# Delta-rule mixer of a Trainium2 kernel: the state loop with paired products, and other places for the decay sums, the key tokens and the second first level

## Chip, cores and metric

One core of one Trainium2 chip. The metric is the device time of one execution in microseconds, as the median of repeated runs.

## What is computed

Two stacks of layers run one after the other on 256 tokens of width 1024. The first has two layers with gated feed-forward blocks, one recurrent block and one attention block; the second has four layers: delta rule, short convolution, sparse attention, delta rule, each between two feed-forward blocks. The change touches the delta-rule mixer alone, which runs twice (turns `u` = 0 and 1), with 8 heads of 128 by 128 and chunks of 64 tokens, so 4 chunks:

```python
gc = jnp.cumsum(g, axis=-1)                       # per chunk: the decay sums
decay = jnp.exp(jnp.where(causal, gc[..., :, None] - gc[..., None, :], -jnp.inf))
A = jnp.where(strict, jnp.einsum('bhncd,bhned->bhnce', k_beta, k) * decay, 0.0)
u = triangular_solve(eye + A, v * beta[..., None])
w = triangular_solve(eye + A, k_beta * jnp.exp(gc)[..., None])
def step(state, inp):                             # once per chunk
    qd, kd, u_c, w_c, a_c, gl = inp
    v_new = u_c - w_c @ state
    o = qd @ state + a_c @ v_new
    state = state * gl + kd.T @ v_new
    return state, o
# then: rmsnorm(o) * silu(gate), and a projection
```

## The kernel before

Each engine has its own program (`pe_`, `act_`, `dve_`, `pool_`, `sp_`), in an order written out by hand, and semaphores tie them. An engine that waits holds up all that stands behind the wait on it.

Weights come in slabs of 1 MB through a ring of three: SyncE loads `raw`, ScalarE copies it to `w_hi` (L106), VectorE subtracts to `w_lo` (L114), and TensorE multiplies three times (L130 to L135). A load starts when VectorE has split the slab three before it. All matrices in the projections are in this split form; the rest of the mixer multiplies plain float32 numbers, where one matrix product shows as two records.

The mixer's steps are: `qa` (2 projection steps), `ab` (1, narrow), `qb` (10), `gate` (4), then the levels, then the state loop, then `w_out`. After every step each engine runs what `beside_qkv(s)` (s = 2 to 11) or `beside_gate(s)` (s = 0 to 3) puts there:

- every step to s = 9: TensorE sums the squares of queries and keys of an earlier step (L1645, 8 records);
- s = 2: gate inputs are transposed. s = 3 on ScalarE and s = 4 on VectorE: a softplus by hand, which ends in `g` (L1917);
- s = 5: TensorE waits for `g` and forms its sums over chunks (L1653, L1654). s = 6: VectorE reads them into `cum` and `kds` (L1920, L1921), and TensorE waits for that and transposes `cum` (L1657). s = 7: ScalarE reads the transposed sums and takes exponentials (L1814 to L1816);
- s = 9: TensorE turns the keys to token form in banks 4 to 7 (L1630), s = 10: ScalarE copies them (L1821), s = 11: TensorE waits for that and spreads the decay sums over banks 4 and 5 (L1669);
- gate s = 0: the values are turned (L1630), s = 1: products of keys with keys and queries (L1687). VectorE reads the four gate steps (`read_gate`, L1963) with `first_level(0)` (L1949 to L1959) after the second and `first_level(1)` after the fourth.

The levels invert the triangular matrices by doubling: TensorE's L1703, ScalarE's copies L1847 and L1852, VectorE's L1979 and L1981. ScalarE takes the gate's silu (L1844) ahead of its first copy. Then L1733 makes `u`, which ScalarE copies (L1858), and L1740 makes `wT`, which VectorE copies (L1988) behind two weight splits.

The state loop has 4 chunks x. Per chunk there are four groups of 8 products, two half-groups (b) of 4 heads each, on TensorE in this order: `w` by state (L1752) to banks 4 and 5, `q` by state (L1758) to banks 2 and 3, `kd` by the new values (L1770) to banks 0 and 1, and `AQ` by the new values (L1780) to banks 6 and 7. The tokens of a chunk lie on half of the 128 partitions: even chunks on rows 0 to 63, odd ones on rows 64 to 127. VectorE takes the new values (L1995) and the new state (L2003, L2006); ScalarE scales the old state (L1864) and what comes from `q` (L1872). For each pair of chunks t the outputs are added (L2015 to L2018), squared (L1880), summed (L2024), rooted (L1884) and applied to the gate (L2035); GpSimd multiplies gate and output (L1571). Behind the last of it `pe_to_operand` (L1066) transposes the result, ScalarE and VectorE split it, and `w_out` begins.

Of the kernel before, what the change touches and what calls it, by code (L numbers as in the profile page):

```python
# [12 lines left out]
P = 128  # L13
# [1045 lines left out]
def pe_to_operand(c, pe, st, src, ready, count):  # L1059

    m = st.operand
    pe.wait_ge(c.sem(ready), count)
    for g in range(KD // 2):
        for k in (2 * g, 2 * g + 1):
# [299 lines left out]
def pe_fa(c, pe, st):  # L1364
# [4 lines left out]
    pe_to_operand(c, pe, st, v.o, "head_out_read", st.heads + PAIRS)  # L1369
# [48 lines left out]
def gdn_views(c):  # L1418
# [19 lines left out]
    class V:  # L1438
# [15 lines left out]
        o2 = arena(c, 2048, P, G_MATS, G_DIM)  # L1454
        state = c.xn[:, 0, :].rearrange("p (h d) -> p h d", h=G_HEADS)
        decayed = c.xn[:, 1, :].rearrange("p (h d) -> p h d", h=G_HEADS)
# [63 lines left out]
def pool_gdn(c, pool, st):  # L1520
# [8 lines left out]
    pool.wait_ge(c.sem("gdn_tokens_read"), 2 * u + 1)  # L1529
# [10 lines left out]
    pool.wait_ge(c.sem("gdn_tokens_read"), 2 * u + 2)  # L1540
# [25 lines left out]
    for t in range(TOKS):  # L1566
        pool.wait_ge(c.sem("gdn_og"), 6 * u + t + 1)
        pool.wait_ge(c.sem("gdn_o"), 2 * u + t + 1)
        for b in range(2):
            gate = v.gate[:, t, 512 * b:512 * (b + 1)].rearrange("p (h d) -> p h d", h=4)  # L1570
            g.tensor_tensor(out=gate, in0=gate, in1=v.o[:, tile_of(b, t), :], op=ALU.mult).then_inc(c.sem("gdn_og"), 1)  # L1571
# [41 lines left out]
def pe_gdn(c, pe, st):  # L1613
# [3 lines left out]
    spread_bank = (4, 5)  # L1617
# [7 lines left out]
    def to_tokens(n0):  # L1625

        for b in range(2):
            for t in range(TOKS):
                for h4 in range(4):
                    last = tr(c.bank[4 + 2 * b + t][:, h4 * P:(h4 + 1) * P],  # L1630
                              v.cv[:, n0 + 4 * b + h4, t * P:(t + 1) * P], c.ident[:])
        return last

    def beside_qkv(s):
# [14 lines left out]
        if s == 5:  # L1649
# [12 lines left out]
        if s == 11:  # L1662
            pe.wait_ge(c.sem("gdn_tokens_read"), 2 * u + 1)
# [79 lines left out]
    for x in range(2 * TOKS):  # L1743
        t, ch = x // 2, x % 2
        r, tok = rows_of(ch), chunk_of(t, ch)
        fresh = v.v_new if x else v.u
        if x:
            for b in range(2):
                pe.wait_ge(c.sem("gdn_state"), 6 * u + 2 * (x - 1) + b + 1)
                pe.wait_ge(c.sem("gdn_wT"), 2 * u + b + 1)  # L1750
                for h4 in range(4):
                    last = mm(c.bank[4 + b][r, h4 * P:(h4 + 1) * P], v.wT[:, ch, 8 * b + 4 * t + h4, :],  # L1752
                              v.state[:, 4 * b + h4, :], start=True, stop=True)
                last.then_inc(c.sem("gdn_ws"), 1)
            if x == 2:
                pe.wait_ge(c.sem("gdn_qs_read"), 2 * u + 1)
            for h in range(G_HEADS):
                last = mm(c.bank[2 + h // 4][r, h % 4 * P:(h % 4 + 1) * P], v.cv[:, h, tok], v.state[:, h, :],  # L1758
                          start=True, stop=True)
            last.then_inc(c.sem("gdn_qs"), 1)  # L1760
        for b in range(2):
            if x == 0:
                pe.wait_ge(c.sem("gdn_u_read"), 2 * u + b + 1)
                pe.wait_ge(c.sem("gdn_tokens_scaled"), 6 * u + 2 + b + 1)
            else:
                pe.wait_ge(c.sem("gdn_v_new"), 6 * u + 2 * (x - 1) + b + 1)
            if x < 2 * TOKS - 1:
                for h4 in range(4):
                    z = 8 * b + 4 * t + h4
                    last = mm(c.bank[b][:, h4 * P:(h4 + 1) * P], v.kd[r, z, :], fresh[r, z, :], start=True, stop=True)  # L1770
                last.then_inc(c.sem("gdn_kv"), 1)
        if x == 0:
            pe.wait_ge(c.sem("gdn_A_level"), 10 * u + 6)
            pe.wait_ge(c.sem("gdn_wT"), 2 * u + 2)
        if x == 2:
            pe.wait_ge(c.sem("gdn_o"), 2 * u + 1)
        for b in range(2):
            for h4 in range(4):
                z = 8 * b + 4 * t + h4
                last = mm(c.bank[6 + b][r, h4 * P:(h4 + 1) * P], v.AQ[r, z, 0, :], fresh[r, z, :], start=True, stop=True)  # L1780
        if ch:
            last.then_inc(c.sem("gdn_intra"), 1)
    pe_to_operand(c, pe, st, c.mix_out, "gdn_out", 4 * u + 4)
# [4 lines left out]
def act_gdn(c, act, st):  # L1788
# [16 lines left out]
    def beside_qkv(s):  # L1805
# [6 lines left out]
        if s == 7:  # L1812
# [1036 lines left out]
```

## Time and profile before

| | us |
|---|---|
| median of 3 runs | 3473.82 |
| lowest, highest | 3468.11, 3473.93 |
| the profiled execution | 3468.13 |
| its span | 3466.4 |
| TensorE busy | 3304.8 (95%) |
| VectorE busy | 1892.6 (55%) |
| ScalarE busy | 1572.5 (45%) |
| GpSimd busy | 182.1 (5%) |
| mean granted TensorE clock | 0.973 |

Two of the three runs lie near 3473.9 and one near 3468.1, as the profiled one. The span is 1.7 us shorter than the execution's own time. Times in the text are microseconds from the start of the span. A row of the timeline gives the start, the time until the last record of the row ended, engine, line, operation and operand, and in brackets the idle time before it with what ended it. The duration of a row of pipelined matrix products reaches beyond the start of the next row, so groups are measured from start to start.

### The profile page before, as it was taken

To read this page: it belongs to the slowest core of one execution; us is meant where nothing else is said; L and a number is where in the kernel's file an instruction comes from. 1 tells how busy PE (TensorE), PEld (TensorE's weight loads), DVE (VectorE), ACT (ScalarE), POOL (GpSimd) and SP (SyncE) were. 2 spreads that over 40 slices of the span, in tenths; PEclk is the share of its full clock that TensorE was granted. 3 is DMA by queue.
4 is the path that set the end of the run, shared out by engine and by line. 5 is a ranking of instruction groups with operands and counts; after the bars stand their busy time and mean duration, and the time that the engine had idled before them with its cause. 6 is when DMAs were issued, how large, how long until landed. Compare 5 with 4: busy or idle time off the path is not lost.

```text
span 3466.4 us, 49360 instructions
## 1 busy us (share of the span) xinstructions
PE 3304.8 (95%) x19456; PEld 2804.1 (81%) x19456; DVE 1892.6 (55%) x2076; ACT 1572.5 (45%) x1851; POOL 182.1 (5%) x185
## 2 busy tenths in 40 slices
PE   8997799899999999899999999999999999989899
PEld 6887788788778888887888888888777888889787
DVE  4456655555555556655455555455655555565554
ACT  4446344344544545534444434444445444464443
POOL 0000000100000300020000000000320000003000
PEclk9998899899999999999999999999989999999999
DMA  6543255355245555414555546555522556541264
GB/s 213 187 125 88 84 194 193 117 175 189 104 161 184 171 192 162 134 41 143 189 182 186 171 158 194 185 181 192 153 85 84 187 168 205 171 144 65 97 192 135
DMA packets 423769, 535.45 MB, mean 154 GB/s; under 512 B 21122, under 2 KB 370798, under 8 KB 423632
## 3 DMA queue, kind: packets, MB, share of 16 engines
q1 hardware_dynamic: 421840, 528.76, 46.8%
q0 software_dynamic: 1792, 4.72, 0.6%
q8 instruction: 103, 1.69, 0.2%
q14 instruction: 34, 0.28, 0.0%
HBM read 532.36 MB, written 1.05 MB: 154 GB/s over the span
## 4 chain that ended last, share of the span: by engine, by line
PE 91%; DVE 5%; ACT 3%; issue 1%; DMA 0%; SPq 0%; DVEq 0%; ACTq 0%
PE banks L133 24%; PE banks L135 23%; PE banks L134 23%; PE banks L130 3%; PE banks L132 3%; PE banks L131 3%; PE banks L318 2%; PE banks L1703 2%; DVE w_lo L114 1%; DVE arena L718 1%; PE banks L253 1%; PE banks L1127 1%; ACT xT_hi L191 1%; PE banks L1139 1%; PE banks L246 0%
## 5 line engine op out<-in xcount | busy, mean ns | idle before, releaser
L114 DVE TENSOR_TENSOR w_lo<-raw,w_hi 128x2048 fp32r<-128x2048 f32 x514 | 1179.4, 2300 | 669.3 <-ACT w_hi L106 669.2
L106 ACT ACTIVATE w_hi<-raw 128x2048 fp32r<-128x2048 f32 x514 | 982.2, 1916 | 561.6 <-PE banks L135 453.8
L133 PE MATMUL banks<-w_hi,xT_hi 128*128 128x512 f32 (+3 forms) x2688 | 1036.9, 386 | 66.0 <-issue 33.2
L135 PE MATMUL banks<-w_hi,xT_lo 128*128 128x512 f32 (+3 forms) x2688 | 1022.6, 380 | 0.0
L134 PE MATMUL banks<-w_lo,xT_hi 128*128 128x512 f32 (+3 forms) x2688 | 1020.8, 380 | 0.0
L133 PEld LDWEIGHTS banks<-w_hi,xT_hi 128*128 128x128 f32 (+1 forms) x2688 | 512.6, 191 | 164.3 <-issue 38.6
L135 PEld LDWEIGHTS banks<-w_hi,xT_lo 128*128 128x128 f32 (+1 forms) x2688 | 512.0, 190 | 96.4
L134 PEld LDWEIGHTS banks<-w_lo,xT_hi 128*128 128x128 f32 (+1 forms) x2688 | 513.2, 191 | 90.4
L133 PE MATMUL banks<-w_hi,hidT_hi 128*128 128x512 f32 x1056 | 411.9, 390 | 0.0
L135 PE MATMUL banks<-w_hi,hidT_lo 128*128 128x512 f32 x1056 | 411.1, 389 | 0.0
L134 PE MATMUL banks<-w_lo,hidT_hi 128*128 128x512 f32 x1056 | 410.9, 389 | 0.0
L130 PE MATMUL banks<-xT_hi,w_hi 128*128 128x256 f32 (+2 forms) x984 | 285.8, 290 | 4.4 <-DVE xT_lo L226 4.4
L131 PE MATMUL banks<-xT_lo,w_hi 128*128 128x256 f32 (+2 forms) x984 | 281.8, 286 | 0.0
L132 PE MATMUL banks<-xT_hi,w_lo 128*128 128x256 f32 (+2 forms) x984 | 281.7, 286 | 0.0
L391 ACT ACTIVATE silu<-banks,rstd 128x256 f32<-128x256 f32 x264 | 111.1, 472 | 370.5 <-PE banks L135 370.4
L396 ACT ACTIVATE hidT_hi<-banks 128x512 fp32r<-128x512 f32 x120 | 71.8, 599 | 450.8 <-PE banks L318 450.8
L135 PEld LDWEIGHTS banks<-w_hi,hidT_lo 128*128 128x128 f32 x1056 | 198.2, 188 | 41.3
L134 PEld LDWEIGHTS banks<-w_lo,hidT_hi 128*128 128x128 f32 x1056 | 198.3, 188 | 41.0
L133 PEld LDWEIGHTS banks<-w_hi,hidT_hi 128*128 128x128 f32 x1056 | 198.2, 188 | 40.9
L441 DVE TENSOR_TENSOR hidT_lo<-banks,hidT_hi 128x512 fp32r<-128x512 f32 x120 | 83.0, 692 | 247.5 <-ACT hidT_hi L396 247.4
L435 DVE SCALAR_TENSOR_TENSOR hid<-banks,rstd,silu 128x256 f32<-128x256 f32 x264 | 115.7, 479 | 164.3 <-ACT silu L391 164.3
L130 PEld LDWEIGHTS banks<-xT_hi,w_hi 128*128 128x128 f32 (+2 forms) x984 | 180.9, 184 | 5.9 <-DVE xT_lo L226 3.3
(424 smaller groups left out, 2485.8 us busy)
## 6 DMA issues: line engine op xcount, KB each, us to landing
raw<-ffn_w_gate_up SPq DMA_DIRECT2D x352, 512.0 KB
raw<-ffn_w_down SPq DMA_DIRECT2D x264, 512.0 KB
raw<-ffn_w_gate SPq DMA_DIRECT2D x88, 512.0 KB
raw<-ffn_w_up SPq DMA_DIRECT2D x88, 512.0 KB
raw<-gdn_w_in SPq DMA_DIRECT2D x64, 512.0 KB
raw<-sc_w_in SPq DMA_DIRECT2D x24, 512.0 KB
raw<-rg_w_in SPq DMA_DIRECT2D x32, 336.0 KB
raw<-nsa_w_in SPq DMA_DIRECT2D x20, 512.0 KB
```

Source lines behind the costliest of these rows:

```text
L106: c.nc.scalar.activation(c.w_hi[r][:], c.raw[r][:], ACT.Copy).then_inc(c.sem("w_hi_split"), 1)
L114: c.nc.vector.tensor_tensor(c.w_lo[r][:], c.raw[r][:], c.w_hi[r][:].bitcast(F32), ALU.subtract).then_inc(c.sem("w_lo_split"), 1)
L130: mm(out, w_hi, x_hi, start=start, stop=False)
L131: mm(out, w_hi, x_lo, start=False, stop=False)
L132: return mm(out, w_lo, x_hi, start=False, stop=stop)
L133: mm(out, x_hi, w_hi, start=start, stop=False)
L134: mm(out, x_hi, w_lo, start=False, stop=False)
L135: return mm(out, x_lo, w_hi, start=False, stop=stop)
L391: c.nc.scalar.activation(c.silu[:, t, :], c.bank[gu + t][:, 0:FCOLS], ACT.Silu, scale=c.rstd[:, t:t + 1]).then_inc(c.sem("silu_ready"), 1)
L396: c.nc.scalar.activation(c.hidT_hi[:].rearrange("p q t -> p (q t)"), c.bank[HT][:], ACT.Copy).then_inc(c.sem("hiddenT_hi_ready"), 1)
L435: vector.scalar_tensor_tensor(c.hid[:, t, :], c.bank[gu + t][:, FCOLS:2 * FCOLS], c.rstd[:, t:t + 1], c.silu[:, t, :], ALU.mult, ALU.mult) ...
L441: vector.tensor_tensor(c.hidT_lo[:].rearrange("p q t -> p (q t)"), c.bank[HT][:], c.hidT_hi[:].rearrange("p q t -> p (q t)").bitcast(F32), ...
```

## The change

It changes the mixer's programs at five places.

1. The decay sums move: TensorE forms them at s = 7 and not 5, VectorE reads them at s = 7 and not 6, TensorE transposes them at s = 9 and not 6, ScalarE reads them at s = 9 and not 7.
2. The key tokens are turned in two parts: three banks (4, 5, 6) at s = 9, the fourth part at s = 11 into bank 4; ScalarE copies them at s = 10 and s = 11. The spread goes to banks 5 and 6.
3. `first_level(1)` runs ahead of `read_gate(3)`.
4. ScalarE copies `wT`, and VectorE does its third weight split with the first two, ahead of the state loop. ScalarE loads the square root's table ahead of the `u` copies.
5. In the state loop, products go in alternating pairs: `q` by the state of chunk x-1 with `w` by the same state for chunk x, which write different halves of the output partitions, and `AQ` of chunk x-1 with `kd` of chunk x, which read different halves of the rows; the last two `AQ` products too, into one bank. The state is kept in three buffers. ScalarE's and VectorE's steps are cut into half-groups; squares are summed on ScalarE with `accum_out` per head; ScalarE reads the first chunk's output; the tail is interleaved by half-group, and `pe_to_operand` waits per bank.

The core of the diff:

```diff
-        if s == 5:
+        if s == 7:
             pe.wait_ge(c.sem("gdn_g_ready"), u + 1)
...
-        if s == 6:
+        if s == 9:
             pe.wait_ge(c.sem("gdn_gc_sums"), u + 1)
             tr(c.bank[7][0:G_MATS, 128:256], flat(v.cum), c.ident[:]).then_inc(c.sem("gdn_gc"), 1)
-        if s == 9:
             pe.wait_ge(c.sem("gdn_activated"), 12 * u + 8)
+            to_tokens(8, [(0, 0, 4), (0, 1, 5), (1, 0, 6)])
+        if s == 11:
+            pe.wait_ge(c.sem("gdn_tokens_read"), 3 * u + 1)
+            to_tokens(8, [(1, 1, 4)])
             pe.wait_ge(c.sem("gdn_gcT"), u + 1)
-            to_tokens(8).then_inc(c.sem("gdn_tokens"), 1)
...
+    for x in (1, 2):
+        for b in range(2):
+            pe.wait_ge(c.sem("gdn_state"), 6 * u + 2 * (x - 1) + b + 1)
+            pe.wait_ge(c.sem("gdn_wT"), 2 * u + b + 1)
+            for h4 in range(4):
+                if x == 2:
+                    q = from_q(1, b, h4)
+                last = from_w(x, b, h4)
+            last.then_inc(c.sem("gdn_ws"), 1)
...
         for b in range(2):
+            pe.wait_ge(c.sem("gdn_v_new"), 6 * u + 2 * (x - 1) + b + 1)
             for h4 in range(4):
+                inside = within(x - 1, b, h4)
+                last = to_state(x, b, h4)
+            inside.then_inc(c.sem("gdn_intra"), 1)
+            last.then_inc(c.sem("gdn_kv"), 1)
+    for b in range(2):
+        pe.wait_ge(c.sem("gdn_state"), 6 * u + 4 + b + 1)
+        for h4 in range(4):
+            from_q(2, b, h4)
+            last = from_w(3, b, h4)
+        last.then_inc(c.sem("gdn_ws"), 1)
+    for b in range(2):
+        pe.wait_ge(c.sem("gdn_qs_read"), 4 * u + b + 1)
+        for h4 in range(4):
+            last = from_q(3, b, h4)
+        last.then_inc(c.sem("gdn_qs"), 1)
+        pe.wait_ge(c.sem("gdn_v_new"), 6 * u + 4 + b + 1)
+        for h4 in range(4):
+            within(2, b, h4)
+            last = within(3, b, h4)
+        last.then_inc(c.sem("gdn_intra"), 1)
+    pe_to_operand(c, pe, st, c.mix_out, "gdn_out", [4 * u + 3, 4 * u + 3, 4 * u + 4, 4 * u + 4])
...
     decay_state(1)
-    from_state(0)
     decay_state(2)
-    squares(0)
-    root(0)
-    from_state(1)
-    squares(1)
-    root(1)
+    for b in range(2):
+        first_chunk(b)
+        from_state(0, b)
+    for b in range(2):
+        squares(0, b)
+    from_state(1, 0)
+    root(0, slice(0, 8), 1)
+    squares(1, 0)
+    from_state(1, 1)
+    root(1, slice(0, 4), 2)
+    squares(1, 1)
+    root(1, slice(4, 8), 3)
...
     read_gate(2)
+    first_level(1)
     read_gate(3)
-    first_level(1)
...
     new_values(2)
-    outputs(0)
     new_state(2)
-    mean_squares(0)
+    for b in range(2):
+        outputs(0, b)
     new_values(3)
-    dve_split(c, dve, next_split(gate, 3, 0))
-    gated(0)
-    outputs(1)
-    mean_squares(1)
-    gated(1)
+    mean_squares(0, slice(0, 8), 2)
+    outputs(1, 0)
+    factors(0, slice(0, 8), 1)
+    gated(0, 0)
+    mean_squares(1, slice(0, 4), 3)
+    outputs(1, 1)
+    gated(0, 1)
+    factors(1, slice(0, 4), 2)
+    gated(1, 0)
+    mean_squares(1, slice(4, 8), 4)
+    factors(1, slice(4, 8), 3)
+    gated(1, 1)
```

## Rows read from the trace of the kernel before

**Rows 1.** The page, part 1 (TensorE) and part 4 (the chain that ended last).

```profile
PE 3304.8 (95%) x19456; PEld 2804.1 (81%) x19456; DVE 1892.6 (55%) x2076; ACT 1572.5 (45%) x1851; POOL 182.1 (5%) x185
...
PE 91%; DVE 5%; ACT 3%; issue 1%; DMA 0%; SPq 0%; DVEq 0%; ACTq 0%
```

**Rows 2.** Timeline, TensorE, projection steps: start us, us, engine, line (last row: second turn).

```profile
1404.32 0.95 PE L1645 MATMUL banks<-ones,arena 128*128 128x1 f32 x8
...
1408.20 0.40 PE L1653 MATMUL banks<-silu,post_gain 128*128 128x16 f32 x2 [2.93 <-DVE silu L1917]
...
1422.24 0.38 PE L1657 MATMUL banks<-ident,silu 128*16 128x128 f32 x1 [5.30 <-DVE silu L1921]
...
1430.10 0.95 PE L1645 MATMUL banks<-ones,arena 128*128 128x1 f32 x8
...
1458.12 2.08 PE L1669 MATMUL banks<-hid,ident 16*64 16x64 f32 x64 [0.45 <-ACT arena L1821]
...
3101.90 0.38 PE L1657 MATMUL banks<-ident,silu 128*16 128x128 f32 x1 [5.30 <-DVE silu L1921]
```

**Rows 3.** Windows: length, busy by engine, then granted clock, DMA share, GB/s.

```profile
1422.20:1430.10 7.90, 7.86 (x49) 7.86 (x50) 0.00 (x0) 0.00 (x0) 0.00 (x0) 0.71 0.43 133
1430.10:1436.75 6.65, 6.65 (x58) 6.65 (x57) 4.82 (x7) 5.36 (x8) 0.00 (x0) 1.00 0.01 2
```

**Rows 4.** The page, part 5, one TensorE weight load (busy, mean ns of one).

```profile
L133 PEld LDWEIGHTS banks<-w_hi,xT_hi 128*128 128x128 f32 (+1 forms) x2688 | 512.6, 191 | 164.3 <-issue 38.6
```

**Rows 5.** Timeline, TensorE, start of the levels.

```profile
1491.60 1.15 PE L1703 MATMUL banks<-ident,arena 64*64 64x64 f32 x32 [0.78 <-DVE mix_out L1963]
1494.97 1.97 PE L1703 MATMUL banks<-ident,arena 64*64 64x64 f32 x32 [2.23 <-DVE arena L1958]
1496.73 1.49 PE L1703 MATMUL banks<-arena 64*64 64x64 f32 x24
```

**Rows 6.** Timeline, ScalarE, start of the levels.

```profile
1494.13 1.91 ACT L1844 ACTIVATE mix_out<-mix_out 128x2048 f32<-128x2048 f32 x1
1495.95 0.58 ACT L1847 ACTIVATE arena<-banks 128x512 f32<-128x512 f32 x1
```

**Rows 7.** Timeline, TensorE, the state loop from its start to the operand's transposes.

```profile
1533.88 2.00 PE L1770 MATMUL banks<-arena 64*128 64x128 f32 x16
...
1537.69 1.96 PE L1752 MATMUL banks<-xn,arena 128*64 128x128 f32 x16
1539.49 1.91 PE L1758 MATMUL banks<-xn,arena 128*64 128x128 f32 x16
1541.33 2.05 PE L1770 MATMUL banks<-arena 64*128 64x128 f32 x16
1543.31 1.96 PE L1780 MATMUL banks<-arena 64*64 64x128 f32 x16
...
1556.34 1.96 PE L1780 MATMUL banks<-arena 64*64 64x128 f32 x16
1565.48 3.67 PE L1066 MATMUL banks<-ident,mix_out 128*128 128x128 f32 x16 [7.19 <-DVE mix_out L2035]
```

**Rows 8.** Timeline, TensorE, products on alternating halves of rows, columns, rows.

```profile
921.25 0.93 PE L1127 MATMUL banks<-arena 64*128 64x128 f32 x8
...
1475.06 3.71 PE L1687 MATMUL banks<-arena 128*64 128x128 f32 x64
...
1530.25 3.79 PE L1740 MATMUL banks<-arena 64*128 64x64 f32 x64
```

**Rows 9.** Timeline, VectorE, one read of the state loop.

```profile
1538.82 0.69 DVE L1995 TENSOR_TENSOR arena<-arena,banks 64x512 f32<-64x512 f32 x1 [2.21 <-PE banks L1752]
```

**Rows 10.** Timeline, ScalarE, the state loop's scaled copies.

```profile
1536.64 2.45 ACT L1864 ACTIVATE xn<-xn,hid 128x128 f32<-128x128 f32 x8 [5.24 <-DVE xn L2003]
1541.44 2.15 ACT L1872 ACTIVATE arena<-banks,silu 64x128 f32<-64x128 f32 x8 [2.35 <-PE banks L1758]
```

**Rows 11.** The chain in time: ScalarE squares accumulated, 512 wide (start, us).

```profile
208.78 2.72 ACT xn L174 x8
```

More of the change, by code:

```diff
@@ L1054, in dve_rg, with pe_to_operand @@
     dve_residual(c, dve, st)
-def pe_to_operand(c, pe, st, src, ready, count):
-    m = st.operand
-    pe.wait_ge(c.sem(ready), count)
+def pe_to_operand(c, pe, st, src, ready, counts):
     for g in range(KD // 2):
+        pe.wait_ge(c.sem(ready), counts[g])
         for k in (2 * g, 2 * g + 1):
@@ L1453, in gdn_views @@
         v_new = arena(c, 10240, P, G_MATS, G_DIM)
-        o2 = arena(c, 2048, P, G_MATS, G_DIM)
-        state = c.xn[:, 0, :].rearrange("p (h d) -> p h d", h=G_HEADS)
-        decayed = c.xn[:, 1, :].rearrange("p (h d) -> p h d", h=G_HEADS)
+        o2 = u
+        state = [c.xn[:, t, :].rearrange("p (h d) -> p h d", h=G_HEADS) for t in range(TOKS)
+                 ] + [arena(c, 2048, P, G_HEADS, G_DIM)]
         gate = c.mix_out
@@ L1623, in chunk_of, with to_tokens @@
         return slice(t * P + G_CHUNK * ch, t * P + G_CHUNK * (ch + 1))
[L1625 to L1632, printed above, removed]
+    def to_tokens(n0, parts):
+        for b, t, bank in parts:
+            for h4 in range(4):
+                last = tr(c.bank[bank][:, h4 * P:(h4 + 1) * P], v.cv[:, n0 + 4 * b + h4, t * P:(t + 1) * P], c.ident[:])
+        last.then_inc(c.sem("gdn_tokens"), 1)
     def beside_qkv(s):
@@ L1858, in act_gdn @@
         scalar.activation(flat(group(v.u, b)), c.pairs[b][:], ACT.Copy).then_inc(c.sem("gdn_u_read"), 1)
+    for b in range(2):
+        act.wait_ge(c.sem("gdn_uw"), 4 * u + 2 + b + 1)
+        scalar.activation(v.wT[:, :, 8 * b:8 * b + 8, :], c.pairs[2 + b][:].rearrange("p (a z s) -> p a z s", a=2, z=8),
+                          ACT.Copy).then_inc(c.sem("gdn_wT"), 1)
     def decay_state(x):
-        act.wait_ge(c.sem("gdn_state"), 6 * u + 2 * (x - 1) + 2)
-        for h in range(G_HEADS):
-            n = x // 2 * G_HEADS + h
-            last = scalar.activation(v.decayed[:, h, :], v.state[:, h, :], ACT.Copy, scale=v.elast[:, x % 2, n:n + 1])
@@ L1865, in decay_state @@
-        last.then_inc(c.sem("gdn_state_decayed"), 1)
-    def from_state(t):
-        act.wait_ge(c.sem("gdn_qs"), 3 * u + 1 + 2 * t)
+        for b in range(2):
+            act.wait_ge(c.sem("gdn_state"), 6 * u + 2 * (x - 1) + b + 1)
+            for h in range(4 * b, 4 * b + 4):
+                n = x // 2 * G_HEADS + h
+                last = scalar.activation(v.state[x][:, h, :], v.state[x - 1][:, h, :], ACT.Copy,
+                                         scale=v.elast[:, x % 2, n:n + 1])
+            last.then_inc(c.sem("gdn_state_decayed"), 1)
@@ new lines, in squares, with root @@
+    def squares(t, b):
+        act.wait_ge(c.sem("gdn_o"), 4 * u + 2 * t + b + 1)
+        for h4 in range(4):
+            z, h = 8 * b + 4 * t + h4, 4 * b + h4
+            last = scalar.activation(v.o2[:, z, :], v.o[:, z, :], ACT.Square, accum_out=v.o_ms[:, t, h:h + 1])
+        last.then_inc(c.sem("gdn_o_squares"), 1)
+    def root(t, heads, count):
+        act.wait_ge(c.sem("gdn_o_ms"), 3 * u + count)
+        scalar.activation(v.o_f[:, t, heads], v.o_ms[:, t, heads], ACT.Sqrt, bias=v.eps
+                          ).then_inc(c.sem("gdn_o_root"), 1)
@@ L1983, in dve_gdn @@
                 last.then_inc(c.sem("gdn_inverse"), 1)
-    dve_split(c, dve, next_split(gate, 1, 0))
-    dve_split(c, dve, next_split(gate, 2, 0))
-    for b in range(2):
-        dve.wait_ge(c.sem("gdn_uw"), 4 * u + 2 + b + 1)
-        copy(v.wT[:, :, 8 * b:8 * b + 8, :], c.pairs[2 + b][:].rearrange("p (a z s) -> p a z s", a=2, z=8)).then_inc(c.sem("gdn_wT"), 1)
+    for s in range(1, gate.steps):
+        dve_split(c, dve, next_split(gate, s, 0))
     def new_values(x):
@@ new lines, in mean_squares, with factors, gated @@
+    def mean_squares(t, heads, count):
+        dve.wait_ge(c.sem("gdn_o_squares"), 4 * u + count)
+        tt(v.o_ms[:, t, heads], v.o_ms[:, t, heads], v.qs2[:, t, heads], ALU.mult).then_inc(c.sem("gdn_o_ms"), 1)
+    def factors(t, heads, count):
+        dve.wait_ge(c.sem("gdn_o_root"), 3 * u + count)
+        chain(vector.reciprocal(v.o_f[:, t, heads], v.o_f[:, t, heads]))
+        chain(tt(v.o_f[:, t, heads], v.o_f[:, t, heads], v.qs[:, t, heads], ALU.mult))
+    def gated(t, b):
+        dve.wait_ge(c.sem("gdn_og"), 6 * u + 2 + 2 * t + b + 1)
+        og = v.gate[:, t, 512 * b:512 * (b + 1)].rearrange("p (h d) -> p h d", h=4)
+        tt(og, og, over(v.o_f[:, t, 4 * b:4 * b + 4], G_DIM), ALU.mult).then_inc(c.sem("gdn_out"), 1)
```

162 lines of the change are left out of this document (68 added, 94 removed).

## The prediction

> **What bounds the kernel.** I read the page first: TensorE is busy 95% of the span and holds 91% of the chain that ended last [rows 1]. So the change pays only where TensorE idles, works at a low clock, or gets less work. The timeline of TensorE over the mixer shows where that is. It waits 2.93 for `g` at 1408.20 and 5.30 for `cum` at 1422.24, 0.45 for the key tokens at 1458.12, 0.78 and 2.23 at the start of the levels, and 7.19 behind the state loop [rows 2, 5, 7]. The second turn has the same wait of 5.30 at 3101.90 [rows 2], so I work out one turn and double it. The windows show that a wait costs more than its length: the step behind the 5.30 ran at a mean granted clock of 0.71 (half speed for the first part, 1.2 of 2.4 GHz), while the next ran at 1.00 and took 6.65 [rows 3].
>
> **The decay sums (place 1).** From 1404.32 to 1430.10 two projection steps pass, in 25.78 [rows 2]. Two ordinary ones take 2 x 6.65 = 13.30 [rows 3]. The excess of 12.48 is the two waits, the slow clock behind each, and about 0.5 of sums and transpose that only move. The waits go because `g`, made by VectorE by 1408.2, is wanted after step 7 instead of 5, more than 9 later, and `cum` after step 9, two steps behind its sums. Next late is ScalarE: its exponentials and their table load now stand in s = 9 and push the key copy at s = 10 back; the shorter copy (three banks, not four) gives that back, so I leave the 0.45 wait where it is. VectorE's softplus still stands in its queue at s = 4, with two weight splits behind it; the slabs are split three steps ahead, so TensorE doesn't see it. Gain: 12.0 per turn, no more than 12.5, and half of it if VectorE or ScalarE can't follow steps of 6.65 without the pause (the ordinary step has them busy 4.82 and 5.36 of 6.65 [rows 3]).
>
> **The key tokens (place 2).** The same 16 transposes and copies, 12 and 4 instead of 16. The last copy comes behind step 11 on ScalarE, in front of the square root; GpSimd's scaling of the keys starts about 5 later and now falls beside VectorE's split and gap arithmetic, for which TensorE waits after the first gate step. Cost between 0 and 1.0; I take 0.3.
>
> **First level (place 3).** TensorE waits 2.23 for `first_level(1)` [rows 5]. The move makes that ready ahead of 1491.60. But then the silu of the gate is late: ScalarE is in it until 1496.04 and only then copies the first half-group [rows 6], and the next products start at 1496.73 in any case [rows 5]. So the wait of 2.23 becomes a wait on ScalarE. Gain 0.2, between -1.5 and 1.7, depending on where in it the clock is at half.
>
> **The copies of `wT` and the splits (place 4).** ScalarE is free there, and VectorE's three splits end before the first product of the state is ready. Worth 0 by itself; it lets VectorE take the first state at once. The table load of the square root falls into a wait of ScalarE.
>
> **The state loop (place 5), TensorE's side.** Start to start, a group of 8 unpaired products takes 1.80 to 1.98 [rows 7]. Before, the loop is 13 such groups (4 chunks of 4, less three), back to back: 1533.88 to 1556.34 + 1.96 = 1558.3. Afterwards 4 groups (`q` with `w` for two chunks' worth, `AQ` with `kd` for two) become pairs. Columns first: products that alternate column halves ran 32 in 3.64 at 1475.06 [rows 8], or 0.114 each against 0.23 unpaired, so `q` with `w` costs half. Rows: the scores at 921.25 alternate row halves in the 64x128 form; four products, two of 128 and two of 256 columns, took 0.93 to the end of the last [rows 8], where 0.23 a 128 columns would be 1.4. That speaks for overlap. The other row-alternating row, 32 products of 64 columns in 3.6 at 1530.25, comes to 0.113 each, as much as one product alone would take at 0.23 per 128 columns; it speaks against, or its weight loads bound it. No row mixes 64x64 with 64x128. I take overlap.
>
> Then the schedule, from 1533.88, in half-groups of 4 heads: 0.95 a half-group, paired or not. `kd` of chunk 0, `w` of 1, pairs, `q`/`w` of 2, pairs, `q`/`w` of 3 are 12 half-groups, 11.4 to 1545.3. VectorE follows each in 0.2 plus 0.69 [rows 9], which the other half-group covers. From there ScalarE is the bound. It has decayed the state of chunk 1 by about 1542.0 (0.306 a head [rows 10]). Then come two first-chunk reads of 0.6 (as the copy in [rows 6]) and eight scaled copies of 0.27 [rows 10]: 1545.4. Then eight squares with accumulation, 0.41 each (0.306 plus the 0.1 by which 0.68 for a 512-wide one [rows 11] exceeds the 0.58 of [rows 6]): 1548.6. `q` of chunk 3, first half: 1549.7. VectorE adds (0.7): 1550.4. Four squares: 1552.0; second half's scaled copies: 1553.1; VectorE adds: 1553.8; four squares: 1555.5; then scale, root, reciprocal and factor, 1.0, and the gate, 0.7: 1557.2. The first two banks of `pe_to_operand` can start at 1555.5, at half clock behind a wait of 6, so they take half of 3.67 [rows 7] to 1557.4, and the others end at 1559.3. Before, they ended at 1565.48 + 3.67 = 1569.15 [rows 7]. Gain: 9.9. Bounds: 1.3 less if an accumulating square takes 0.49; 1.8 more if the clock is full for the transposes.
>
> If the `AQ`/`kd` pairs don't overlap, their four half-groups cost 0.94 more each; 3.5 of these 3.8 reach ScalarE's chain, and the gain is 6.4. From the rows, changing form between groups costs up to 0.18 (1.98 from 1541.33 to 1543.31 against 1.80) and as little as 0.04 [rows 7]. Paid at each of the 32 alternating products a turn that is 1.3 to 5.8 on top.
>
> The Trainium skill, in "TensorEngine Tiling (Array Packing)", section "Key Properties", says that changing the tiling mode, not just the tile, drains TensorE. By it the mixed pairs of 64x64 and 64x128 would neither overlap nor run back to back. That is the third case below; the trace has the price of a change between groups only.
>
> **Sum.** Per turn 12.0 - 0.3 + 0.2 + 9.9 = 21.8; two turns 43.6. Against the profiled execution, 3468.13 - 43.6 = 3424.5. The runs before lie at 3468.1 (one) and 3473.9 (two), so the median may stand up to 5.7 above a profile. I forecast 3427.
>
> **Rivals.**
> 1. All as above: 3425 to 3430. Chance 0.55.
> 2. `AQ` and `kd` don't overlap: 2 x 3.5 = 7 less gain: 3431 to 3437. For it the row at 1530.25, against it the scores. 0.23.
> 3. They don't, and each change of form costs 0.18: 11.6 more: 3443 to 3449. 0.12.
> 4. The projections' waits come back as a wait for ScalarE or VectorE, half of 12.0 lost twice: 3437 to 3442. Against it: both are under 85% busy in an ordinary step. 0.07.
> 5. Slower: each of the 64 mixed products runs wholly alone, load and product not overlapped. A lone record took 0.38 [rows 2] and a load 0.19 [rows 4]; two of each are 1.14 instead of 0.23, 58 in all, so 3468.1 - 36.6 + 58 = 3490. It decides against the change from 0.57 extra per product on. Groups of one form run back to back, which speaks against it. 0.03.
>
> The range reaches from 3414 (rival 1 with the clock falling nowhere at 1458, 1495 and 1565, some 5 a turn) to 3448. What a measurement can tell from no change is 0.2%, or 7. Only case 5 is not faster; I leave a further 0.01 for no change: 0.96 faster, 0.01 same, 0.03 slower.
>
> **What would show it.** In the trace of the changed kernel: no wait at the sums of `g` or at the transpose of `cum`, and steps 5 to 8 of 6.65 each at clock 1.00; TensorE waiting some 3 for ScalarE's copy ahead of the levels; a mixed half-group of 8 products in 0.95 (rival 1), 1.9 (rival 2) or 2.1 to 3.3 (rival 3); ScalarE without gaps from chunk 1's state on; the operand's transposes ending 9.9 earlier against the loop's start. I am wrong if half-groups of pairs take over 2, or if the waits in the steps reappear at s = 9 to 11.

## The result and the profile after

The changed kernel takes 3458.57 us (median of 7 runs, 3453.81 to 3460.68); the kernel before, in runs on the same chip, 3473.78 (7 runs, 3465.83 to 3474.10). The ratio is 0.9966, with a 95% interval of 0.9956 to 0.9976: faster, by about 15 us, where 43.6 were forecast. The time lies above the upper end of the range (3448). The profiled execution took 3460.26 with a span of 3458.5, which is 7.9 less than the profiled one before.

The page of the kernel after, part 1 (busy time of each engine), against [rows 1]:

```profile
PE 3317.0 (96%) x19456; PEld 2801.2 (81%) x19456; DVE 1885.7 (55%) x2066; ACT 1584.4 (46%) x1921; POOL 190.4 (6%) x185
```

TensorE is busy for 12.2 us more than before, with the same 19456 records. Waits have gone, so some of the products must have become dearer. Those of the projection steps have not. TensorE's timeline of the kernel after (start us, us, engine, line), against [rows 2]:

```profile
1404.03 0.95 PE L1642 MATMUL banks<-ones,arena 128*128 128x1 f32 x8
...
1417.33 0.95 PE L1642 MATMUL banks<-ones,arena 128*128 128x1 f32 x8
1418.14 0.37 PE L1650 MATMUL banks<-silu,post_gain 128*128 128x16 f32 x2
...
1431.88 0.27 PE L1654 MATMUL banks<-ident,silu 128*16 128x128 f32 x1
```

Two steps pass from 1404.03 to 1417.33, in 13.30 and not 25.78; the step with the sums takes 7.09, that is 0.44 over 6.65. Neither sums nor transpose of `cum` waits. 12.48 - 0.44 = 12.04 a turn, against a forecast of 12.0. The window of one such step stands against the second of [rows 3] (length, busy by engine, then granted clock, DMA share, GB/s): the clock is at its full 2.4 GHz.

```profile
1424.42:1431.07 6.65, 6.65 (x59) 6.65 (x58) 4.81 (x7) 3.28 (x4) 0.00 (x0) 1.00 0.53 160
```

TensorE's waits between there and the levels, against the last rows of [rows 2] and [rows 5]:

```profile
1455.10 1.97 PE L1628 MATMUL banks<-ident,arena 128*128 128x128 f32 x16 [1.19 <-DVE arena L1978]
...
1479.28 2.08 PE L1701 MATMUL banks<-ident,arena 64*64 64x64 f32 x64 [0.78 <-DVE mix_out L2010]
1484.26 8.30 PE L1701 MATMUL banks<-arena 64*64 64x64 f32 x224 [2.90 <-ACT arena L1874]
```

The 1.19 is new: TensorE waits for VectorE's gap arithmetic ahead of the value tokens. The 2.90 is the wait for ScalarE that the prediction put in place of the 2.23 for VectorE. The 0.45 for the key tokens, which the prediction left in place, is 0.3 now and stands ahead of their fourth part.

The state loop is where the time went. TensorE's timeline, against [rows 7]:

```profile
1522.23 2.00 PE L1758 MATMUL banks<-arena 64*128 64x128 f32 x16
1524.16 1.96 PE L1746 MATMUL banks<-xn,arena 128*64 128x128 f32 x16
1526.12 0.40 PE L1762 MATMUL banks<-arena 64*64 64x128 f32 x2
1526.45 0.48 PE L1758 MATMUL banks<-arena 64*128 64x128 f32 x2
1526.87 0.43 PE L1762 MATMUL banks<-arena 64*64 64x128 f32 x2
...
1532.33 0.47 PE L1746 MATMUL banks<-xn,arena 128*64 128x128 f32 x1
...
1540.15 0.68 PE L1762 MATMUL banks<-arena 64*64 64x128 f32 x2
...
1541.48 0.68 PE L1762 MATMUL banks<-arena 64*64 64x128 f32 x2
...
1556.94 3.68 PE L1065 MATMUL banks<-ident,mix_out 128*128 128x128 f32 x16 [4.42 <-DVE mix_out L2074]
```

One f32 product is two records here. L1762 is an `AQ` product (64x64), L1758 one of `kd` (64x128). From `AQ` to the next `AQ` it is 0.75 to 0.78 (the first two at 1526.12 and 1526.87): over the eight pairs, 1526.12 to 1532.33, 0.776 a pair, so 3.1 for a half-group instead of the 0.95 of the forecast. Further on a pair takes 1.33 (1540.15 to 1541.48). The windows show that the granted clock was low there (columns as above):

```profile
1522.23:1532.33 10.10, 10.10 (x70) 7.39 (x68) 3.67 (x6) 4.75 (x13) 0.00 (x0) 0.99 0.71 236
1532.33:1535.89 3.56, 3.56 (x34) 3.35 (x34) 1.37 (x2) 2.71 (x9) 0.00 (x0) 0.54 0.00 0
1535.89:1542.80 6.91, 6.91 (x28) 4.10 (x28) 1.37 (x2) 1.88 (x6) 0.00 (x0) 0.73 0.00 1
```

The granted clock was 0.99 in the first stretch, 0.54 behind the first run of mixed pairs and 0.73 in the next run, although TensorE shows as busy without a gap (10.10 of 10.10, 3.56 of 3.56, 6.91 of 6.91). In turn 2 the clock stayed low from about 3205 to 3228, and only the loop's last groups ran at full clock again:

```profile
3205.00:3228.00 23.00, 23.00 (x114) 16.33 (x115) 6.00 (x10) 8.32 (x34) 2.48 (x2) 0.50 0.00 1
```

So the 7.19 wait of [rows 7] did shrink, to 4.42, but the products ahead of it took more than that back.

From one turn's squares of the input norm (ScalarE, L174) to its last addition (VectorE, L730) I cut each mixer turn into three. The marks come from the chain in order of time; of the kernel after, turn 1:

```profile
1357.80 1.41 ACT xn L174 x4
...
1556.94 3.69 PE banks L1065 x16
1586.15 1.30 DVE h L730 x2
```

For the other marks the timeline has TensorE's first `kd` row (1522.23 here) and first transpose of the operand. In us, turn 1 / turn 2 (the labels are those of the experiments below):

| kernel | squares to loop start | loop start to operand | operand to end | both turns | less than before |
|---|---|---|---|---|---|
| before | 175.78 / 175.54 | 31.60 / 31.61 | 28.55 / 28.51 | 471.59 | |
| after | 164.43 / 164.48 | 34.71 / 38.97 | 29.21 / 29.12 | 460.92 | 10.7 |
| e4_places_1_2_3 | 164.44 / 164.47 | 31.60 / 31.60 | 29.03 / 26.95 | 448.09 | 23.5 |
| e2_qw_grouped | 164.44 / 164.36 | 32.76 / 32.74 | 28.52 / 27.18 | 450.00 | 21.6 |
| e1_mixed_grouped | 164.44 / 164.40 | 25.62 / 25.63 | 28.88 / 28.59 | 437.56 | 34.0 |
| e3_both_grouped | 162.98 / 164.43 | 26.23 / 26.23 | 27.18 / 28.66 | 435.71 | 35.9 |
| e7_wide_first_chunk | 164.46 / 164.37 | 25.87 / 27.40 | 28.57 / 26.97 | 437.64 | 34.0 |
| e8_wide_rest_grouped | 162.98 / 164.40 | 23.44 / 23.44 | 27.09 / 27.14 | 428.49 | 43.1 |
| e9_sums_at_8 | 163.26 / 163.24 | 25.62 / 25.63 | 29.22 / 29.12 | 436.09 | 35.5 |
| e10_state_in_halves | 164.44 / 164.47 | 21.54 / 21.55 | 28.98 / 26.97 | 427.95 | 43.6 |
| e11_same_order_by_kind | 164.44 / 164.42 | 24.19 / 24.19 | 27.08 / 26.97 | 431.29 | 40.3 |
| e12_level_behind_gate | 164.44 / 164.90 | 21.55 / 21.54 | 28.94 / 29.11 | 430.48 | 41.1 |
| e13_halves_sums_at_8 | 163.27 / 163.22 | 21.56 / 21.56 | 27.08 / 26.98 | 423.67 | 47.9 |

The kernel after gains 11.35 and 11.06 ahead of the loop and loses 3.1 and 7.4 in it, with 0.7 and 0.6 behind it: 10.7 together. The profiled executions differ by 7.9, so 2.8 went elsewhere: in the stretch between 2443.06 and 3033.03, whose code is the same, the kernel after took 589.97 and the one before 587.20. In the first 29.36 of it TensorE was busy for 25.26 in both, but at a granted clock of 0.88 after and 1.00 before. Whether that has to do with the change is open.

### The profile page after: what moved, and what is told of

Its sections match the earlier page's. It is cut to its first block, busy times and chain, and to the rows that moved or that the text cites. A ratio compares the mean times of both kernels' runs of the same rounds, so it can differ in the third digit from the quotient of the medians.

```text
span 3458.5 us, 49418 instructions
## 1 busy us (share of the span) xinstructions
PE 3317.0 (96%) x19456; PEld 2801.2 (81%) x19456; DVE 1885.7 (55%) x2066; ACT 1584.4 (46%) x1921; POOL 190.4 (6%) x185
## 4 chain that ended last, share of the span: by engine, by line
PE 92%; DVE 4%; ACT 3%; issue 1%; DMA 0%; SPq 0%; DVEq 0%; ACTq 0%
PE banks L133 24%; PE banks L135 23%; PE banks L134 23%; PE banks L130 3%; PE banks L131 3%; PE banks L132 3%; PE banks L318 2%; PE banks L1701 1%; PE banks L253 1%; PE banks L1758 1%; DVE w_lo L114 1%; ACT w_hi L106 1%; PE banks L1126 1%; PE banks L1750 0%; PE banks L1138 0%
```

## The experiments

Each run below is given by its median, and in brackets by its ratio to the kernel before with a 95% interval. Line numbers of TensorE's products can differ by a few between the kernels.

The theory: the term that failed is the alternation of `AQ` (64x64) and `kd` (64x128). Neither do two such products overlap nor do they follow each other at their ordinary pace, and the clock falls behind them. The rival: the `q`/`w` pairs are at fault, which run at half clock as well. The first four kernels ran with one set of runs of the kernel before (3469.82, 3466.00 to 3473.92).

**Grouping one kind of pair, or both.** e1 keeps every product and takes the `AQ` of a half-group ahead of its `kd`:

```diff
             for h4 in range(4):
                 inside = within(x - 1, b, h4)
+            for h4 in range(4):
                 last = to_state(x, b, h4)
```

> Theory A (the mixed pairs cost more than they save): in the changed kernel a half-group of AQ and kd products, alternating, took 3.1 us where eight unpaired ones of before took 1.9. Here the four AQ products of a half-group stand in a row, then the four kd products, all else as in the changed kernel. A expects 1.9 to 2.0 per half-group, 1.2 less in each of the four of a turn, so 9 to 10 us over both turns, and up to 10 more because TensorE's clock, which fell to half inside the alternating products, stays full: about 3440 to 3450. Rival B (the loop is slower because of its new waits and the cut into half-groups): grouping changes nothing, 3456 to 3460.

e2 leaves those alone and does the same to the other pairs; e3 does both:

```diff
                 if x == 2:
                     q = from_q(1, b, h4)
+            for h4 in range(4):
                 last = from_w(x, b, h4)
...
             from_q(2, b, h4)
+        for h4 in range(4):
             last = from_w(3, b, h4)
```

> The q and w products of the changed kernel alternate between column halves and still took 0.217 us each, as unpaired ones. Here the four q products of a half-group come first, then the four w products. Theory A (these pairs gain nothing): the time stays within 3 us of the changed kernel's. Rival B (they gain something that the start times hide): 2 to 7 us slower.

> Both kinds of pairs grouped. If the two effects are separate, this is as the run with the mixed products grouped, within 3 us: 3440 to 3450. If it is clearly slower than that run, the q and w pairs do gain where the clock is full.

Measured: e1 3432.41 (0.9891, 0.9874 to 0.9907), e2 3450.05 (0.9946, 0.9929 to 0.9964), e3 3436.60 (0.9904, 0.9888 to 0.9921). e1 and e3 lie below the 3440 to 3450 expected, and e2 lies some 8 below the changed kernel, where it was expected within 3 us of it or slower. TensorE's timeline in e1:

```profile
1525.39 1.05 PE L1762 MATMUL banks<-arena 64*64 64x128 f32 x8
1526.38 1.16 PE L1758 MATMUL banks<-arena 64*128 64x128 f32 x8
1527.46 1.08 PE L1762 MATMUL banks<-arena 64*64 64x128 f32 x8
...
1529.56 0.32 PE L1750 MATMUL banks<-xn,arena 128*64 128x128 f32 x1
1529.57 0.32 PE L1746 MATMUL banks<-xn,arena 128*64 128x128 f32 x1
1529.72 0.27 PE L1750 MATMUL banks<-xn,arena 128*64 128x128 f32 x1
```

Four `AQ` and four `kd` take 0.99 + 1.08 = 2.07, where alternating they took 3.1; the products are the same. One form behind another costs 0.25 to 0.27 a product, the alternation 0.39. The clock was 1.00 through all products of e1's loop. The loop falls to 25.62.

The same rows show `q` (L1750) and `w` (L1746) starting together: two to each 0.22, sixteen in 1.9, so columns overlap. The runs of e2 speak against the rival: with `q` and `w` apart the loop is still 32.8, the mixed pair still takes 0.775, and the clock still falls behind each run of them, near 1532.5 and 1542.8. But e2 is not without effect, for its loops are 2.0 and 6.2 shorter than the changed kernel's (34.71 and 38.97). Its windows for the first grouped `q` and `w` and for the second run of mixed pairs are:

```profile
1532.61:1536.61 4.00, 4.00 (x34) 3.83 (x33) 1.37 (x2) 3.12 (x10) 0.00 (x0) 0.59 0.00 0
1536.61:1542.85 6.24, 6.24 (x34) 3.86 (x33) 1.37 (x2) 1.49 (x5) 0.00 (x0) 0.99 0.00 1
```

The second run of mixed pairs had the full clock here, where the changed kernel had lost it near 1539. So the mixed pairs bring the clock down, but what stands between their runs has a part in how long it stays down; alternating `q` and `w` alone, as in e1, do not lower it. In e3 the sixteen `q` and `w` took 2.5 instead of e1's 1.9, and its loop is 0.6 longer. The intervals of e1 and e3 overlap, but all four times of e3 (3434.63 to 3437.63) lie above all four of e1 (3431.41 to 3434.16), so these pairs do gain where the clock is full.

**The steps alone.** e4 is the kernel before with places 1 to 3 and nothing of 4 and 5:

```diff
-        if s == 5:
+        if s == 7:
             pe.wait_ge(c.sem("gdn_g_ready"), u + 1)
...
-        if s == 6:
+        if s == 9:
             pe.wait_ge(c.sem("gdn_gc_sums"), u + 1)
...
     read_gate(2)
+    first_level(1)
     read_gate(3)
-    first_level(1)
```

> The kernel before with the projection steps of the change alone: decay sums, key tokens and second first level at their new places, while the state loop, the wT copies, the splits and the tail are as before. Theory A (the steps gave 11.7 us a turn and the loop took a part back): 23 us less than before in both turns, about 3448 to 3452, and faster than the whole change by some 8. Rival B (the steps' gain depends on the new loop, or comes back at the next wait): less than 12 us below before.

Measured: 3445.38 (3444.46 to 3447.37), 0.9929 (0.9913 to 0.9946), 24.4 less than before. The steps' share of the forecast was 2 x (12.0 - 0.3 + 0.2) = 23.8. Of the 23.5 that the profiled turns gained, 22.4 lie ahead of the loop and 1.1 behind the operand. So the steps give nearly what was foreseen, and places 4 and 5 as written take 13 of it back.

**Is it the form or the row halves?** The next kernels ran with other runs of the kernel before (3470.44, 3466.09 to 3474.19). In e7 the `AQ` products of chunk 0 get the form of `kd`: 128 output columns of which 64 are read.

```diff
     def within(x, b, h4):
         r, z = rows_of(x % 2), mat(x, b, h4)
+        if x == 0:
+            return mm(c.bank[6 + b][:, h4 * P:(h4 + 1) * P], v.AQ[r, z, :, :], values(x)[r, z, :], start=True, stop=True)
```

> The changed kernel with one edit: in the pairs of chunk 1 the AQ product takes 128 columns of weights (AQ and the matrix beside it) and so has the 64x128 form of the kd product with which it alternates; the output rows that this adds are overwritten later. Chunk 2's pairs stay mixed, 64x64 with 64x128. Theory F (the price is the change of form): chunk 1's eight products of a half-group take about 1.0 us, overlapped, where they took 3.1, and chunk 2's still 3.1. Theory R (row halves don't overlap where the outputs share columns): chunk 1's stay at 1.9 or above.

Measured: 3433.81 (3433.12 to 3434.50), 0.9895 (0.9875 to 0.9915). TensorE's timeline in e7, the pairs that now have one form:

```profile
1526.99 0.27 PE L1763 MATMUL banks<-arena 64*128 64x128 f32 x1
1527.02 0.27 PE L1758 MATMUL banks<-arena 64*128 64x128 f32 x1
1527.10 0.27 PE L1763 MATMUL banks<-arena 64*128 64x128 f32 x1
```

They lie 0.03 apart and repeat after 0.11: sixteen products in 2.0, 1.0 a half-group. So products on different row halves do overlap, as the prediction took it, if both have the same form. The second run of pairs kept its two forms and its 0.775, and the clock fell behind it alone, in turn 1 from 1536.7 to 1539.6 and in turn 2 for longer (the loop takes 27.40 there against 25.87).

e8 puts the best of both together: one form and alternating in the first run, grouped in the second.

```diff
                 inside = within(x - 1, b, h4)
-                last = to_state(x, b, h4)
+                if x == 1:
+                    last = to_state(x, b, h4)
+            if x == 2:
+                for h4 in range(4):
+                    last = to_state(x, b, h4)
```

> Chunk 1's pairs in one form and alternating, chunk 2's AQ and kd products grouped. Theory F: 1.0 us per half-group less in chunk 1 than with both grouped (2.1), so 2 less a turn on TensorE, of which ScalarE's chain keeps most: 3427 to 3432, against 3432.4 with both grouped. Theory R: equal to that or slower.

Measured: 3426.64 (3425.18 to 3433.60), 0.9881 (0.9864 to 0.9898). The loop is 23.44, 2.2 below e1's, and the clock stays at 1.00 in it.

**One form everywhere.** A 128-wide `AQ` of chunk 1 would overwrite the rows of chunk 0 in its bank. e10 goes the other way: each `kd` product becomes two of 64x64, so that a run of pairs is made of three products to a head on three quarters of the array, one more than before.

```diff
+    def to_state_half(x, b, h4, side):
+        r, z, out = rows_of(x % 2), mat(x, b, h4), rows_of(side)
+        return mm(c.bank[b][out, h4 * P:(h4 + 1) * P], v.kd[r, z, out], values(x)[r, z, :], start=True, stop=True)
...
                 inside = within(x - 1, b, h4)
-                last = to_state(x, b, h4)
+                to_state_half(x, b, h4, x % 2)
+                last = to_state_half(x, b, h4, 1 - x % 2)
```

> The changed kernel, but the kd product is made as two products of 64 weight columns each, so that all three products of a head have the 64x64 form and alternate without a change of form. Theory F: no switch to pay and the first two on opposite quarters overlap: 1.4 to 1.9 us per half-group instead of 3.1, the clock stays full, 3424 to 3433 in all. Theory R (alternating the row halves costs in itself): 3 us per half-group or more, and no faster than 3450.

Measured: 3426.70 (3423.93 to 3427.61), 0.9873 (0.9856 to 0.9889). TensorE's timeline in e10, where L1766 is an `AQ` product and L1762 one half of a `kd` product:

```profile
1522.20 2.00 PE L1758 MATMUL banks<-arena 64*128 64x128 f32 x16
...
1526.22 0.27 PE L1766 MATMUL banks<-arena 64*64 64x128 f32 x1
1526.26 0.28 PE L1762 MATMUL banks<-arena 64*64 64x128 f32 x2
1526.33 0.27 PE L1766 MATMUL banks<-arena 64*64 64x128 f32 x1
...
1533.63 1.04 PE L1750 MATMUL banks<-arena 128*64 128x128 f32 x8
1535.19 1.09 PE L1766 MATMUL banks<-arena 64*64 64x128 f32 x16 [0.53 <-DVE arena L2044]
...
1543.74 0.47 PE L1065 MATMUL banks<-ident,mix_out 128*128 128x128 f32 x1 [5.42 <-DVE mix_out L2079]
```

Three products pass every 0.22 (three records each 0.11), 24 in 1.9. That is 0.95 a half-group, where theory F expected 1.4 to 1.9. From 1522.20 to 1533.63 it is 11.43; the prediction had 12 half-groups, 11.4. The operand starts 21.54 behind the loop's start, where the prediction had 1555.5 - 1533.88 = 21.6. Against before, the operand starts 10.06 earlier behind the loop's start; 10.0 were forecast to this point (31.60 - 21.6), and 9.9 to the operand's end.

**Order at one form.** e11 is e10 with the three kinds behind one another in a half-group. It, e12 and e13 ran with the kernel before at 3468.02 (3467.26 to 3470.13).

```diff
                 inside = within(x - 1, b, h4)
-                to_state_half(x, b, h4, x % 2)
-                last = to_state_half(x, b, h4, 1 - x % 2)
+            for side in (x % 2, 1 - x % 2):
+                for h4 in range(4):
+                    last = to_state_half(x, b, h4, side)
```

> The kernel with the state product in two halves (all 64x64; 24 products of a chunk in 1.92 us, 3426.7 us), but inside a half-group the four AQ products come first, then four of one half of kd, then four of the other, so that neighbours share a quarter of the array except at two borders. Same products, same form, same count. Theory A (the gain comes from neighbours on different quarters, which overlap): a product of one quarter takes the 0.23 of an unpaired one, 12 in a half-group take 2.3 to 2.8 instead of 0.95, eq. 4 x 1.4 to 1.8 more in a turn, at clock 1.00: 3438 to 3442. Rival B (one form alone is what counts, the order does not): still 0.95 a half-group, 3427.

Measured: 3429.53 (3426.45 to 3429.89), 0.9888 (0.9872 to 0.9905). The 24 products took from 1525.06 to 1528.51, 3.45 instead of 1.9, and the loop 24.19 instead of 21.54. So order counts, as theory A has it, but a half-group takes 1.7 and not the 2.3 to 2.8 that I expected, and the whole time is far below the 3438 to 3442 of theory A. It is the loop that tells the two orders apart, not the median, which is only 1.8 above e12's on the same chip. TensorE took up products out of the program's order: rows at the border of two kinds alternate, although the program has four products of each kind behind one another (L1766 and L1762 as in e10):

```profile
1525.06 0.73 PE L1766 MATMUL banks<-arena 64*64 64x128 f32 x5
1525.52 0.32 PE L1762 MATMUL banks<-arena 64*64 64x128 f32 x1
1525.62 0.27 PE L1766 MATMUL banks<-arena 64*64 64x128 f32 x1
```

Of the 5.3 that the loops lost, the part behind them gave 1.9 back in turn 1 (27.08 against 28.98).

**Place 3 undone.** e12 is e10 with `read_gate(3)` ahead of `first_level(1)` again.

> The kernel with the state product in two halves (3426.7 us), with place 3 alone undone: VectorE does first_level(1) behind the last gate copy again. The prediction's step: the wait of 2.90 for ScalarE at the second group of level products becomes a wait of about 2.2 for VectorE with the same or a slightly later end, 0.2 a turn dearer: 3427.1, no difference to be measured. Rival: ScalarE itself is held by VectorE's later level, so that the group of products starts later by up to 1.7 a turn: 3430.

Measured: 3427.71 (3427.10 to 3429.23), 0.9882 (0.9865 to 0.9898). TensorE's timeline in e12:

```profile
1478.95 1.15 PE L1701 MATMUL banks<-ident,arena 64*64 64x64 f32 x32 [0.79 <-DVE mix_out L2015]
1482.32 1.15 PE L1701 MATMUL banks<-ident,arena 64*64 64x64 f32 x32 [2.22 <-DVE arena L2010]
1483.94 8.30 PE L1701 MATMUL banks<-arena 64*64 64x64 f32 x224 [0.47 <-ACT arena L1879]
```

The waits are 2.22 for VectorE and 0.47 for ScalarE, and the large group starts 4.99 behind the first, as it does in the kernel after (1484.26 - 1479.28 = 4.98). Up to the loop turn 1 takes the same 164.44, turn 2 0.43 more. By these two turns place 3 is worth 0 to 0.4 a turn; 0.2 had been forecast.

**The new wait of 1.19.** e9 is e1 with the key tokens at one place again (s = 9, four banks) and the transpose of `cum` at s = 8 instead of 9.

```diff
-        if s == 9:
+        if s == 8:
             pe.wait_ge(c.sem("gdn_gc_sums"), u + 1)
             tr(c.bank[7][0:G_MATS, 128:256], flat(v.cum), c.ident[:]).then_inc(c.sem("gdn_gc"), 1)
+        if s == 9:
             pe.wait_ge(c.sem("gdn_activated"), 12 * u + 8)
-            to_tokens(8, [(0, 0, 4), (0, 1, 5), (1, 0, 6)])
+            pe.wait_ge(c.sem("gdn_gcT"), u + 1)
+            to_tokens(8, [(b, t, 4 + 2 * b + t) for b in range(2) for t in range(TOKS)])
...
```

> Mixed products grouped, and place 2 of the change undone: the decay sums are transposed at s = 8 and read by ScalarE there, so all 16 key transposes can stand at s = 9 and all copies at s = 10, and GpSimd starts on the keys some 5 us earlier. Theory G (the wait of 1.19 us at the value tokens comes from GpSimd beside VectorE's gap arithmetic, two of whose instructions took 1.41 instead of 0.43): that wait and the long instructions are gone, 0 to 3 us less over both turns than 3432.4. Rival: ScalarE's and VectorE's own order sets it, and the wait stays at 1 us or more.

Measured: 3433.59 (3431.35 to 3437.42), 0.9898 (0.9882 to 0.9915), not to be told from e1 and not the gain of 0 to 3 expected. Ahead of the loop it is 1.2 a turn shorter than e1 (163.26 and 163.24 against 164.44 and 164.40); part of that is lost again behind the operand. VectorE and GpSimd in the kernel after:

```profile
1450.87 0.68 DVE L1976 TENSOR_TENSOR arena<-banks,silu 128x512 f32<-128x512 f32 x1
1451.59 1.41 DVE L1978 TENSOR_SCALAR arena<-arena 128x512 f32<-128x512 f32 x1
...
1449.99 4.77 POOL L1531 TENSOR_TENSOR arena<-arena,silu 128x1024 f32<-128x1024 f32 x2 [88.72 <-ACT arena L1849]
```

and in e9, with TensorE's first row of the value tokens, which shows no wait:

```profile
1450.70 0.43 DVE L1977 TENSOR_SCALAR arena<-arena 128x512 f32<-128x512 f32 x1
...
1444.16 3.77 POOL L1531 TENSOR_TENSOR arena<-arena,silu 128x1024 f32<-128x1024 f32 x2 [84.56 <-ACT arena L1847]
...
1452.25 1.97 PE L1628 MATMUL banks<-ident,arena 128*128 128x128 f32 x16
```

Where GpSimd multiplies beside it, VectorE's TENSOR_SCALAR, arena to arena, takes 1.41 instead of 0.43. Twice 0.98 is more than the whole wait of 1.19, and without it the wait is gone. GpSimd's pair of products takes 4.77 beside it and 3.77 in e9; the TENSOR_TENSOR that reads a bank takes 0.68 in both. The Trainium skill, in "SBUF — State Buffer", section "SBUF: two separate sides", says that VectorE in a two-port mode and GpSimd take a pair of ports as an exclusive lock, and that the later one blocks. The trace agrees, for both the 1.41 and the 4.77 are longer than the same work apart.

**Both together.** e13 is e10 with e9's edit.

> The state product in two halves together with the key tokens at their old place and the transpose of cum at step 8 (the two edits whose stages were shortest each: 3426.7 us, and 0.7 us a turn less than its own base). Theory: they add up, 0.7 x 2 off 3426.7: 3425.3. Rival: the wait for VectorE in front of the key products was covered by what comes behind it, and nothing adds: 3426.7.

Measured: 3420.74 (3420.12 to 3420.86), 0.9862 (0.9845 to 0.9878), the shortest of all kernels here, 7.0 below e12 on the same chip. The 3425.3 expected was missed by 4.6. Some 1.2 a turn lie ahead of the loop (163.27 and 163.22 against 164.44 and 164.47 in e10), where 0.7 was expected. The rest lies behind the operand: 27.08 and 26.98, against e12's 28.94 and 29.11. Windows from 3.00 behind the operand's start, e10 first:

```profile
1546.74:1549.74 3.00, 1.58 (x6) 1.09 (x5) 1.71 (x3) 1.05 (x2) 0.00 (x0) 0.50 0.00 0
1549.74:1552.74 3.00, 3.00 (x8) 2.30 (x8) 0.00 (x0) 0.00 (x0) 0.00 (x0) 0.51 0.00 0
```

and e13:

```profile
1546.56:1549.56 3.00, 1.59 (x8) 1.13 (x7) 1.70 (x3) 1.05 (x2) 0.00 (x0) 0.94 0.00 0
1549.56:1552.56 3.00, 3.00 (x15) 2.47 (x14) 0.00 (x0) 0.00 (x0) 0.00 (x0) 1.00 0.00 0
```

The clock came back near 1547 in e13 and only behind 1552 in e10, after the same work and waits. The table has this in both directions over its kernels (about 27.0 or 29.0 in the last part of a turn), so part of e13's lead is where the clock's return fell: 2 us a turn, 4 in a run. Whether the edit brings it about is open.

## Why the prediction was wrong

**Decay sums: right.** 12.04 measured in turn 1 for 12.0, with no wait in the steps.

**Key tokens and places 3 and 4: the right cost, sized too small.** From the start of the turn to the loop the kernel after gained 11.35 and 11.06 of 12.04. So the key tokens and places 3 and 4 cost 0.7 to 1.0 together, where 0.1 was forecast. The cost sits where the step named it, GpSimd's scaling beside VectorE's gap arithmetic, but was sized at 0.3 with an end at 1.0, and e9 and e13, which turn the key tokens at one place and transpose `cum` one step earlier, are 1.2 a turn shorter there. Place 3 turned one wait into another, as foreseen.

**The state loop: the step that failed.** "Columns first", the overlap of `q` with `w`, holds. "No row mixes 64x64 with 64x128. I take overlap" does not: the four half-groups of `AQ` and `kd` were put at 0.95 each, and each took 3.1 where the clock was full. That is in the upper part of the third rival's 2.1 to 3.3, and above the "over 2" at which the prediction calls itself wrong. The scores of [rows 8], taken as the evidence, alternate row halves in one form, and one form is what e7 and e10 show to be needed: there they overlap as forecast, at 1.0 and 0.95. The row was read for its halves and not for what it didn't contain.

The runs price the two other cases. Without overlap, and with a change of form only between groups (e1), the loop gains 5.98; the second rival had 6.4, and its 3431 to 3437 holds e1's 3432.41. With a change of form at every product (the kernel after), going by full clock alone, four half-groups cost 4 x (3.10 - 2.07) = 4.1 more than in e1, somewhat below the 5.8 of the third rival. But the loop of turn 1 is 34.71 - 25.62 = 9.1 longer than e1's, and that of turn 2 13.3. The missing 5.0 and 9.2 are what no rival had: the clock. In turn 1 it was granted at 0.54 and 0.73 in the two windows behind the first run, and in turn 2 it stood at half from about 3205 to 3228. That is why the time came out above even the third rival's 3443 to 3449, though its price for a change of form was near.

The Trainium skill, in "TensorEngine Tiling (Array Packing)", section "Key Properties", has it that changing the tiling mode drains TensorE. The runs agree: 0.39 a product alternating, 0.26 in groups, about 0.12 in pairs of one form. The prediction weighed this rule and gave its case 0.12, for want of a row; the row that was there, 0.04 to 0.18 for a change between groups, was itself a price of the change and would have borne more.

**ScalarE's chain: right where it bounds.** In e10, where TensorE keeps to its 11.4, the operand starts at 21.54 for the forecast 21.6. Single terms were off and cancelled: eight accumulating squares took 2.35 (0.29 each) and not 3.3, while a factor of VectorE that takes 0.17 elsewhere took 1.02 at 1541.94, ahead of the gate for which the operand waits. It lies beside a product of GpSimd (from 1541.29 for 1.64) and ended with it. In the kernel after, ScalarE stood idle ahead of them for 7.88, for TensorE was the bound.

**The sum.** Forecast 43.6; the profiled turns of e10 give 43.6 and its median 43.7 below its runs of before. Part of that agreement is luck. Ahead of the loop e10 gains 22.4 where 23.8 were forecast, in the loop 20.1 for 19.8, and 1.1 come from where the clock returned behind the operand, which the forecast didn't have; e12, the same kernel without place 3, gains 41.1. The size of the whole was about right for a kernel whose products have one form, and the changed kernel isn't that one.

## What to carry to other kernels

Pair products on different halves of the array, but give both the same tile form, if need be by cutting the larger in two: three 64x64 products took the time of one, while alternating 64x64 with 64x128 was dearer than no pairs at all. Where the profile has no row of the very combination that a change brings, a row that differs in one respect does not price it, and the doubtful case belongs in the forecast's range with its consequences for the clock. If pairs can't have one form, keep them in groups.

## What the runs showed that I had not expected

- TensorE can show as busy without a gap and still get half the clock: from the end of the first run of mixed pairs on it was 0.54 and 0.73 in turn 1, and 0.50 for 23 us in turn 2. In all kernels without alternating forms it was 1.00 in both turns up to the end of the loop's products. That the slow alternation brings the clock down is shown by e1 and e7. How it acts isn't, nor why grouping `q` and `w` (e2) let the clock stay full in the second run of mixed pairs.
- Products of one form need not be neighbours to overlap: in e11 rows of the next kind alternate with those of the one before, and 24 products took 3.45, where 24 unpaired ones at 0.23 would take 5.5.
- The last `AQ` pairs, on opposite row halves and into one bank, eight products, take 1.03 (1535.19 to 1536.22 in e10), half of what eight unpaired ones take: one bank does not keep them from overlapping.
- Behind the operand's wait the clock came back some 5 us earlier in one kernel than in another with the same work there, worth 2 us a turn.
- VectorE's TENSOR_SCALAR from arena to arena took 1.41 beside GpSimd's product and 0.43 without it.
